# x by groups of 64 tokens, three of them fetched by gathers that leave padding out: a hybrid attention, SSM and expert layer on eight cores

### Which function is being tuned?

```python
# x: (1, 256, 2048); MIX = one hybrid layer, then product-key experts
hn = rms_norm(x, attn_norm)
q, k, v, z, xbc, dt = split(hn @ w_in)                   # 2048 x 5648
att = rms_norm(causal_attention(q, k, v, rel_bias), attn_out_norm)      # 8 heads x 128
xs, b, c = split(silu(causal_dwconv(xbc, conv_w, conv_b)))              # 4 taps
y = rms_norm(ssd(xs, softplus(dt + dt_bias), -exp(a_log), b, c, d_skip) * silu(z), ssm_out_norm)
x = x + concat(att, y) @ w_out                           # 2048 x 2048
# experts: 8 heads, the best 16 of 128 x 128 by two sub-keys each
h = rms_norm(x, ffn_norm)
eidx, gates = best_16(h @ peer_wq, subkeys)              # 128 experts a token
x = x + sum_k(gelu(h . u_tab[eidx]) * gates * v_tab[eidx])
return rms_norm(x, final_norm)
```

### Which lines change?

x is laid out as four groups ("ages") of 64 tokens, all 2048 features of each. The newest group comes by a plain transfer at the head of SyncE's queue. The three older ones come by indirect DMAs of GpSimd, 128 rows of 4 KB each. The row numbers of a group that is padding only are set beyond the bound, so that nothing is read or written for it; DVE and GpSimd write zeros into all three groups first. By the windows, cores 0 and 1 leave out three groups of 0.5 MB, cores 2 and 3 two, cores 4 and 5 one, cores 6 and 7 none. The first product waits for all of `xg` instead of a quarter, the sum of squares is formed for each group by a reduction, and 28 products of ones instead of 13 run ahead of the first.

```diff
 SMALLS = 142
+AGE, AGES = 64, W // 64
+SKIPPABLE = AGES - 1
+AWAY = SKIPPABLE * P
+AGE_ORDER = [SKIPPABLE, *range(SKIPPABLE)]
...
-def layer(nc, x_t, weights, w_dt, smalls_in, key_mask, rel_bias, selectors, gains_in,
+def layer(nc, x_t, x_rows, weights, w_dt, smalls_in, key_mask, rel_bias, selectors, gains_in,
...
             held.append((slot, m))
-        xt = ring[:, RING - 2:RING, :].rearrange("p a (c s) -> p (a c) s", s=W)
+        xt = ring[:, RING - 2:RING, :].rearrange("p a (b c s) -> p (a b) c s", c=NC, s=AGE)
...
-        x_landed = [sem(f"x_landed{n}") for n in range(4)]
+        x_landed = [sem(f"x_landed{n}") for n in range(AGES)]
+        ages_landed = sem("ages_landed")
+        age_cleared = [sem(f"age_cleared{n}") for n in range(SKIPPABLE)]
...
         def _(sp):
+            newest = xt[:, AGES - 1, :, :].rearrange("p c s -> p (c s)")
+            sp.dma_start(newest, x_t[AGES - 1]).then_inc(x_landed[AGES - 1], 16)
             for n in range(2):
-
-                for k in ((0,), (1, 2, 3))[n]:
-                    quarter = xt[:, 4 * k:4 * k + 4, :].rearrange("p c s -> p (c s)")
-                    sp.dma_start(quarter, in_partitions(x_t[k])).then_inc(x_landed[k], 16)
...
                     sp.wait_ge(x_own_ready, 1)
-                    sp.wait_ge(xg_ready, 4)
-                    sp.wait_ge(sq_ready, 4)
+                    sp.wait_ge(xg_ready, AGES)
+                    sp.wait_ge(sq_ready, AGES)
...
                 .then_inc(offsets_ready, 1)
+
+            pool.memset(xt[:, SKIPPABLE - 1, :, :], 0.0).then_inc(age_cleared[SKIPPABLE - 1], 1)
+            pool.wait_ge(ages_landed, 16)
+            for n in range(SKIPPABLE):
+                pool.wait_ge(age_cleared[n], 1)
+                pool.indirect_dma_start(
+                    out=xt[:, n, :, :].rearrange("p c s -> p (c s)"), out_offset=None,
+                    in_=x_t.rearrange("a p d -> (a p) d"),
+                    in_offset=bass.IndirectOffsetOnAxis(ap=ages[:, n:n + 1], axis=0), bounds_check=AWAY - 1,
+                    oob_is_err=False).then_inc(x_landed[n], 16)
...
         def _(act):
+            act.dma_start(ages[:, :], x_rows).then_inc(ages_landed, 16)
...
             load_table(ACT.Sqrt)
-            for n in range(4):
+            for n in AGE_ORDER:
                 act.wait_ge(x_landed[n], 16)
-                act.activation(sq[:, 4 * n:4 * n + 4, :], xt[:, 4 * n:4 * n + 4, :], ACT.Square).then_inc(sq_ready, 1)
+                act.activation(sq[:, :, n * AGE:(n + 1) * AGE], xt[:, n, :, :], ACT.Square).then_inc(sq_ready, 1)
...
                 for c in range(NC):
-                    if m == 0 and c % 4 == 0:
-                        pe.wait_ge(xg_ready, c // 4 + 1)
+                    if m == 0 and c == 0:
+                        pe.wait_ge(xg_ready, AGES)
...
                     pe.wait_ge(sq_summed, 1)
-                    for c in range(2):
-                        last = pe.matmul(ps[:, 2, 0:W], ones[:, :], sq[:, c, :], start=(c == 0), stop=(c == 1))
-                    last.then_inc(ssq_ready, 1)
+                    pe.matmul(ps[:, 2, 0:W], ones[:, :], tmp_row[:, :], start=True, stop=True).then_inc(ssq_ready, 1)
...
                         for j in range(J):
-                            last = pe.matmul(ps[j * TO:(j + 1) * TO, 3, i * P:(i + 1) * P], xt[:, 4 * j + i, OWN:W], ident,
+                            last = pe.matmul(ps[j * TO:(j + 1) * TO, 3, i * P:(i + 1) * P], xt[:, AGES - 1, 4 * j + i, AGE - TO:AGE], ident,
...
             pe.wait_ge(ones_ready, 1)
-            keep_busy(13)
+            keep_busy(28)
...
             dve.memset(ps[:, 5, W:2 * W], 0.0).then_inc(dt_cleared, 1)
+            for n in range(SKIPPABLE - 1):
+                dve.memset(xt[:, n, :, :], 0.0).then_inc(age_cleared[n], 1)
...
             dve.wait_ge(smalls_landed, 16)
-            for n in range(4):
+            for n in AGE_ORDER:
                 dve.wait_ge(x_landed[n], 16)
-                dve.tensor_tensor(xg[:, 4 * n:4 * n + 4, :], xt[:, 4 * n:4 * n + 4, :],
-                                  smalls[:, G1 + 4 * n:G1 + 4 * n + 4].unsqueeze(2).broadcast_to([P, 4, W]),
+                dve.tensor_tensor(xg[:, :, n * AGE:(n + 1) * AGE], xt[:, n, :, :],
+                                  smalls[:, G1:G1 + NC].unsqueeze(2).broadcast_to([P, NC, AGE]),
                                   ALU.mult).then_inc(xg_ready, 1)
-            for c in range(2, NC, 2):
-                dve.wait_ge(sq_ready, c // 4 + 1)
-                ins = dve.tensor_tensor(sq[:, 0:2, :], sq[:, 0:2, :], sq[:, c:c + 2, :], ALU.add)
-                if c < NC - 2:
-                    link(ins)
+            for at, n in enumerate(AGE_ORDER):
+                dve.wait_ge(sq_ready, at + 1)
+                if at == SKIPPABLE:
+                    settle()
+                ins = dve.tensor_reduce(tmp_row[:, n * AGE:(n + 1) * AGE],
+                                        sq[:, :, n * AGE:(n + 1) * AGE].rearrange("p c s -> p s c"), AX_X, ALU.add)
+                if at < SKIPPABLE:
+                    chained(ins)
...
         in_maps.append(shared | {
-            "x_t": np.ascontiguousarray(window.T.reshape(4, 4, P // RUN, RUN, W).transpose(0, 3, 2, 1, 4).reshape(4, P, 4 * W)),
+            "x_t": np.ascontiguousarray(window.T.reshape(NC, P, AGES, AGE).transpose(2, 1, 0, 3).reshape(AGES, P, NC * AGE)),
+            "x_rows": np.where(here.reshape(AGES, AGE).any(axis=1)[:SKIPPABLE], np.arange(AWAY).reshape(SKIPPABLE, P).T,
+                               AWAY).astype(np.uint32),
             "smalls_in": np.ascontiguousarray(np.concatenate(
                 smalls + [here.astype(np.float32).reshape(HALVES, P).T], axis=1)),
             "key_mask": np.where(here, 0, -BIG).astype(np.float32)[None, :],
         })
     nc = bacc.Bacc("TRN2", target_bir_lowering=False, num_devices=CORES)
-    order = ("x_t", "weights", "w_dt", "smalls_in", "key_mask", "rel_bias", "selectors", "gains_in",
+    order = ("x_t", "x_rows", "weights", "w_dt", "smalls_in", "key_mask", "rel_bias", "selectors", "gains_in",
              "subkeys", "u_tab", "v_tab")
-    args = [nc.dram_tensor("in_" + n, in_maps[0][n].shape, F32, kind="ExternalInput").ap() for n in order]
+    args = [nc.dram_tensor("in_" + n, in_maps[0][n].shape, U32 if n == "x_rows" else F32, kind="ExternalInput").ap()
+            for n in order]
```

More of the change, by code:

```diff
@@ L174, in layer @@
         spare = sb("spare", [P, 5])
+        ages = sb("ages", [P, SKIPPABLE], U32)
         eps = sb("eps", [P, 1])
```

### Where does the old version spend its time?

The page is one execution under the profiler, slowest core; times in us unless marked ns, Lnnn a source line. Parts: engine busy times, 40 slices in busy tenths (PEclk is TensorE's granted clock), DMA queues, the critical chain, the costliest instruction groups (busy, mean ns, idle before and its releaser), DMA issues.

```text
span 431.5 us, 8989 instructions; the slowest of 8 cores (425.1 to 431.5 us)
## 1 busy us (share of the span) xinstructions
PE 367.2 (85%) x3852; PEld 250.9 (58%) x3852; DVE 162.9 (38%) x399; ACT 107.4 (25%) x217; POOL 70.2 (16%) x83
## 2 busy tenths in 40 slices
PE   4899999999998999853776581789789999999994
PEld 4677777778656767710222160567676667676731
DVE  3548454225342142110302550595533343443411
ACT  2204004000254010000001021367463333333420
POOL 0003000000000000000100236213214444444000
PEclk8899999999999999967566677699899999999998
DMA  7999999999999999999999999999999999999992
GB/s 214 321 334 352 359 343 343 349 343 339 346 337 346 347 344 339 343 340 345 352 334 348 309 342 324 344 336 338 343 335 330 305 330 345 331 343 339 330 311 81
DMA packets 16526, 141.75 MB, mean 329 GB/s; under 512 B 3153, under 2 KB 3699, under 8 KB 4343
## 3 DMA queue, kind: packets, MB, share of 16 engines
q1 hardware_dynamic: 6718, 82.23, 55.6%
q0 software_dynamic: 9472, 57.80, 39.8%
q10 hardware_dynamic: 296, 1.14, 0.8%
HBM read 150.21 MB, written 0.26 MB: 349 GB/s over the span
## 4 chain that ended last, share of the span: by engine, by line
PE 61%; DMA 26%; DVE 5%; ACT 3%; another core or an unknown queue 2%; issue 1%; SPq 1%; DVEq 0%; POOLq 0%; ACTq 0%
DMA ring<-in_weights 20%; PE ps L661 15%; PE ps L999 11%; PE ps L648 6%; PE ps L1011 6%; DMA ring<-in_v_tab,swapped 6%; PE ps L1084 4%; PE ps L880 3%; PE ps L902 2%; PE ps L1020 1%; PE ps L805 1%; PE ps L795 1%; DVE first L1494 1%; SPq L379 1%
## 5 line engine op out<-in xcount | busy, mean ns | idle before, releaser
L661 PE MATMUL ps<-xg,ring 128*128 128x256 f32 x320 | 73.7, 389 | 6.2 <-DMA ring<-in_weights 5.7
L661 PEld LDWEIGHTS ps<-xg,ring 128*128 128x128 f32 x320 | 61.1, 194 | 18.6 <-DMA ring<-in_weights 6.3
L999 PEld LDWEIGHTS ps<-consts,ring 128*128 128x128 f32 x480 | 53.8, 145 | 25.8 <-issue 17.4
L999 PE MATMUL ps<-consts,ring 128*128 128x128 f32 x480 | 63.0, 284 | 6.4 <-ACT conv L589 3.3
L444 POOL DMA_INDIRECT ring<-in_u_tab,wanted x26 | 25.7, 989 | 40.9 <-PE ps L999 18.3
L648 PE MATMUL ps<-ring,uq 128*32 128x256 f32 x256 | 22.5, 516 | 11.3 <-DMA ring<-in_weights 10.5
L589 ACT ACTIVATE vx<-ps 128x512 f32<-128x512 f32 x44 | 24.7, 600 | 28.6 <-PE ps L999 25.4
L1084 PE MATMUL ps<-ring,vx 128*32 128x512 f32 x224 | 29.2, 603 | 0.5 <-DMA ring<-in_v_tab,swapped 0.5
L1556 DVE COPY conv<-ps 128x512 f32<-128x512 f32 x22 | 15.2, 692 | 35.3 <-PE ps L999 33.6
L589 ACT ACTIVATE conv<-ps 128x512 f32<-128x512 f32 x42 | 23.8, 600 | 16.7 <-PE ps L999 14.4
L423 POOL IOTA rs_row<- 128x128 f32 x1 | 0.2, 233 | 168.9 <-DVE uq L1431 168.9
(11 more groups left out here) (320 smaller groups left out, 441.9 us busy)
## 6 DMA issues: line engine op xcount, KB each, us to landing
ring<-in_weights SPq DMA_DIRECT2D x37, 2048.0 KB, 32.5
ring<-in_x_t SPq DMA_DIRECT2D x4, 512.0 KB, 11.2
ring<-in_weights SPq DMA_DIRECT2D x2, 1024.0 KB, 12.5
conv<-in_subkeys ACTq DMA_DIRECT2D x1, 1024.0 KB, 14.1
ring<-in_u_tab,wanted POOLq DMA_INDIRECT x26
ring<-in_v_tab,swapped POOLq DMA_INDIRECT x21
hops<-uq POOLq DMA_DIRECT2D x8, 32.0 KB, 9.8
out<-vx SPq DMA_DIRECT2D x2, 128.0 KB, 1.8
```

The source lines that it names most:

```text
L661: last = pe.matmul(ps[:, m % 2, 0:W], slab(n)[:, c * P:(c + 1) * P], xg[:, c, :], start=(c == 0), stop=(c == NC - 1))
L999: last = pe.transpose(ps[:, turn_bank(4 * at + q), i * P:(i + 1) * P], row(m)[:, c * P:(c + 1) * P], ident)
```

### How fast was the old version?

| what | before |
|---|---|
| time, median of 3 runs (lowest to highest) | 432.05 us (431.88 to 433.87) |
| the profiled execution: its time, and the span on its slowest core (core 1) | 433.29 us, 431.5 us |
| spans of the 8 cores | 425.1 to 431.5 us |
| busy: PE, PEld, DVE, ACT, POOL | 85%, 58%, 38%, 25%, 16% |
| the chain that ended last | PE 61%, DMA 26%, DVE 5%, ACT 3% |
| DMA moved by the core | 141.75 MB, 329 GB/s mean |
| share of the 16 DMA engines: SyncE's queue, GpSimd's queue | 55.6%, 39.8% |

### What happened to the run time?

The kernel now needs 2.9% more time.

The changed kernel took 445.62 us (median of 6 runs, 442.66 to 446.93) against 431.75 us before (median of 6, 431.06 to 433.87): the ratio is 1.029, with a 95% interval of 1.0265 to 1.0319. It is slower by 11 to 14 us, where about 430.4 us was forecast. On two of the chips used, some executions of every kernel, of before too, had cores with a granted clock down to 0.79 and took longer (one of before 460.53 us); the ratios leave those out, the medians contain them.

The account below looks back on a forecast made before the run. DMA transfers were taken to bound the kernel. Core 1 would go from 431.5 to about 427.1 us, leaving core 7 slowest at 429.9, so the end moves 1.6 us, from 432.05 to about 430.4 us; range 426.8 to 433.6 us.

Parts of the forecast that it names:

- the transfers bound the kernel: From 22 to 180 us the DMA engines are busy all the time, at 342 to 347 GB/s.
- x would be in near 17.6 us with nothing left out: On cores 6 and 7 the last part of x lands at about 17.6 us and the first tile starts at 19.
- padding left out would save time from the front: Fewer bytes ahead in the queues save about 4.4 us on cores 0 and 1, 2.9 on 2 and 3, 1.5 on 4 and 5.
- a first tile a few microseconds later is absorbed: On cores 6 and 7 the second tile starts at 26 instead of 21.22 us, paid out of waiting for weights.
- the 70 us for which TensorE later waits for weights: TensorE's later waits of 29.05 and 40.96 us; a first product delayed by less than these costs nothing.
- this way to the other side: On cores 6 and 7 late gathers and a later-freed weight ring add 3 to 5 us, about 434 us; slower: 0.11.

### Why was the prediction wrong?

**The main cause.** The three gathers of x land late: the last at 26.8 us on core 1 and at 36.8 us on core 6, which ends last, where with plain transfers the last part of x had been in at 17.6 us. So the first tile of core 6 starts at 38.2 us, the ring of weights stays full, and its DMA engines, which bound the kernel, are idle for 12.5 of the 16 us from 44 to 60 us. Two runs show both halves of it. With the gathers (and the row numbers and the clearing that belong to them) replaced by plain transfers the kernel took 433.35 us, 1.002 (1.0001 to 1.0039) of before's 432.95 us. With the old kernel's first tile held back to 38.5 to 42.7 us (by a wait for weights, with TensorE idle), and no gather of x at all, it took 448.3 us, 1.035 (1.032 to 1.039) of before.

**That the transfers bound the kernel: right.** The DMA engines were busy all the time from 22 to 180 us before, and a pause of 15.5 us, made on purpose by holding the first tile back, cost about 15 us.

**That x would be in near 17.6 us with nothing left out: wrong, and the first step that failed.** The prediction priced the gathers by their bytes: 1.5 MB, moved at the common rate. What counts is turns. The 128 rows of a gather are 8 for each of 16 DMA engines, and the weights go in runs of 16 KB, which by an estimate from the common rate take 16 KB / (345/16 GB/s) = 0.76 us. If each row waits for one such run, an empty gather takes 8 x 0.76 = 6.1 us, and one with rows of 4 KB takes 8 x 20 KB / 21.6 GB/s = 7.6 us. Measured: 5.7 to 6.0 us on the core that leaves all older groups out, and 7.6 to 7.8 us on one that leaves out none. With the weights of pairs 1 to 5 sent in runs of 4 KB, the gaps fell to 1.7 to 2.1 and 3.4 to 3.5 us. And the packets of core 0 from 16 to 30 us are 296 empty rows beside 298 runs of 16 KB, 262 of which begin within 0.01 us behind the start of an empty row. The Trainium skill, page DMA: Bandwidth & Descriptors, section Queues, rings and completion order, says that each DMA engine goes round the queues it has work for, packet by packet; the trace agrees with such turns. The same page of the Trainium skill takes a packet to hold 9 to 17 descriptors as a rule, by which the 8 rows of an engine might go in one turn, against 8 runs of weights in the next. The gaps would be the same then; the single packets, a run right behind nearly every row, show one row a turn, and decide.

**That padding left out would save time from the front: wrong.** The bytes are saved (core 0 moves 138.45 MB instead of 140.02), but 384 empty packets take their place and their turns. Cores 0 and 1, for which about 4.4 us less was forecast, ended at 434.3 and 434.6 us, where before had 428.0 and 431.5. What they had less to move they spent waiting: the transfers ahead of x were done at about 42.4 us on core 1 and 47.7 us on core 6, and the next pair, which lies on x, could only follow when TensorE had turned the core's own x, at 48.7 and 59.1 us. Whether 1.5 MB fewer would save 4.4 us without the gathers was not tried.

**That a first tile a few microseconds later is absorbed: right in its size, wrong in its bound.** In the run with plain transfers, which waits for all of x, the second tile was done 3 us later than before (31.2 instead of 28.2 us on core 6), and the time moved by 0.4% at most. With the old kernel's first tile held back to 27.9 to 29.0 us by products of ones, and the second done at 42 to 43 us, the pause was 1.6 us at most. But the prediction took as the bound the 70 us for which TensorE later waits for weights. The slack is not there. It is in the ring: core 6, which brings all of x, has filled the slabs ahead of x at about 47.7 us; its transfers then need, first, the own x turned, which comes behind the second tile, and then used slabs. With the own x turned at 46.7 us core 6 of the held-back kernel idled 1.6 us; with it turned at 59.1 us core 6 of the changed kernel idled 12.5 us up to 60 us. Core 0 idled 12.8 us with it turned at 53.8 us, since it had 1.5 MB less to bring, and ended 6.3 us later than before. Behind a full ring a later TensorE is paid in idle DMA time, however long TensorE waits later on. The prediction named just this way to the other side, late gathers and a ring that holds transfers back, with 434 us and a chance of 0.11 for slower; it sized the delay at 5 us, where the second tile was done 27 us later on core 6 (55.3 instead of 28.2 us), about 3 us of them because the two tiles started at a granted clock of 0.50 after 27.9 us without work (17.1 instead of 14.3 us).

**What would not mend it.** With the core's own x turned ahead of the first tile, so that the pair on top of x was free earlier, idle DMA time on core 0 fell only from 12.8 to 11.2 us, and the kernel's best run still took 445.44 us.

**What stays open.** The first gather of a core lands 6 to 13 us after its issue ends, on cores 0, 3, 4 and 6 later than on the others. There also the row numbers, 1.5 KB, land later (GpSimd starts the first gather at 7.2 to 8.7 us against 5.4 to 5.7). By the estimate above, turns explain about 6 to 8 us of it; the rest was not isolated. Core 6 ended 16.4 us later than before and so lost more than its pause: from 80 to 180 us its DMA share was 0.94 at a granted clock of 0.95, both 1.00 before. Why is open; the kernel with the first tile held back lost its 15 us with both at 0.99 or more there. And with weights in runs of 4 KB, the first tile of core 6 at 26.6 us and no pause, the kernel still took 444.56 us, ratio 1.023 (1.011 to 1.035), with cores at granted clocks down to 0.86; that quicker gathers alone bring the time back is thus not shown.

### What carries over to other kernels?

Price a gather that runs beside a stream of large transfers by its turns, not by its bytes: rows for each DMA engine, times the neighbour's run and the row itself, and a row that is left out costs a turn too. In a kernel bound by transfers, ask of every later start not how long the engine waits afterwards but when the buffers ahead of the transfers are full, and what releases the next one; a release that comes after the landing that fills the ring idles the transfers for the difference. Bytes saved ahead of such a wait only lengthen it. Send what the first product needs on the queue of the weights, at its head.

### What did the runs show of the hardware?

- A row that a gather leaves out is still a packet under 512 B (384 more of them on the core that leaves out 384 rows), and under a stream of 16 KB runs it takes about as long to get through as the neighbour's run, 0.71 to 0.75 us (5.7 to 6.0 us for 8).
- Two queues on the same DMA engines took turns run by run and row by row: 298 runs of 16 KB beside 296 empty rows in 14 us of core 0.
- Cutting the neighbour's runs from 16 KB to 4 KB cut the gap between two gathers with rows of 4 KB from 7.6 to 7.8 us to 3.4 to 3.5 us. In the same run core 6 moved less in the first 40 us: 275 instead of 305 GB/s.
- The 1.5 KB of row numbers, issued at 0.75 us, were only in at 6.4 us on core 6 while x and the first slabs were in flight.
- After 27.9 us without work the first two tiles took 17.1 us, at a granted clock of 0.50 at their start; kept busy to the start of its first tile, the same TensorE took 13.98 us for two tiles.
